# The decay sums of a gated DeltaNet scan as one bf16 product of three parts per chunk and direction

## The edit

The running sums of all heads and chunks are now made once per layer and direction: `g_sums` multiplies three copies of `gg` with the triangle, which leaves 96 rows (three copies of 8 chunks by 4 heads) of 128 sums in PSUM. VectorE splits them into three bf16 parts, whose sum is the float value: the first copy is rounded, the others have the rounded value taken off, and again for the third. `gdn` then multiplies these rows by a 0/1 pattern of heads, which gives `Mv[d]`, 96 rows by 4 heads by 128. In a step one bf16 product of 96 rows and 512 columns, whose stationary operand `selb` picks the chunk's rows, takes the place of four float32 products. The order of the inverse's pieces is left as it was.

```diff
+C_HEAD, C_LO1, C_LO2, C_SEL = 200, 204, 205, 206
...
+        selb = sb("selb", [128, 8], BF16)
...
+        g3_at = r.at
...
+        g3 = arena[:, g3_at // 2:g3_at // 2 + 384].bitcast(F32).rearrange("p (d r) -> p d r", d=2)
+        gsp = arena[:, TOP // 2:TOP // 2 + 256].rearrange("p (d c) -> p d c", d=2)
...
+        Mv = [parts0[3].buf([4, 128], BF16), parts1[2].buf([4, 128], BF16)]
...
             def g_sums(l):
                 ps = psf[5]
                 w.wait_ge(*d_tab.at("tab", 0))
-                w.wait_ge(*dve_gdn.at("gg", l))
+                w.wait_ge(*dve_gdn.at("g3", l))
                 for d in range(2):
                     pe.matmul(out=ps[:, d * 32:d * 32 + 32], lhsT=masks[:, d, :], rhs=gg[:, :, d * 4:d * 4 + 4], start=True, stop=True)
+                for d in range(2):
+                    pe.matmul(out=ps[0:96, 128 + d * 128:256 + d * 128], lhsT=g3[:, d, :],
+                              rhs=masks[:, d, :], start=True, stop=True)
                 pe.matmul(out=ps[:, 64:128], lhsT=masks[:, 0, 127:128].to_broadcast([128, 128]), rhs=gg, start=True,
                           stop=True).then_inc(*pe_gdn.up(("gc", l)))
 
@@ -662,11 +671,9 @@
                 if s_ >= 1:
                     w.wait_ge(*dve_gdn.at("Lk", l, s_ - 1, d))
                 else:
-                    w.wait_ge(*dve_gdn.at("tot", l))
-                for h in range(4):
-                    x = pe.matmul(out=ps[:, h * 128:(h + 1) * 128], lhsT=gg[:, c, d * 4 + h:d * 4 + h + 1].to_broadcast([128, 128]),
-                                  rhs=masks[:, d, :], start=(h == 0), stop=False, skip_group_check=True)
-                x.then_inc(*pe_gdn.up(("G",) + k))
+                    w.wait_ge(*dve_gdn.at("Mv", l, d))
+                pe.matmul(out=ps[:], lhsT=selb[0:96, c:c + 1].to_broadcast([96, 128]), rhs=Mv[d][0:96, :, :], start=True,
+                          stop=False, skip_group_check=True).then_inc(*pe_gdn.up(("G",) + k))
...
-                ts(gg, gg, -1.0, ALU.mult).then_inc(*dve_gdn.up(("gg", l)))
+                ts(gg, gg, -1.0, ALU.mult).then_inc(*dve_gdn.up())
+                w.wait_ge(*dve_gdn.now())
+                for d in range(2):
+                    dve.tensor_copy(out=g3[:, d, :].rearrange("p (s c h) -> p s c h", s=3, c=8),
+                                    in_=gg[:, :, d * 4:d * 4 + 4].unsqueeze(1).to_broadcast([128, 3, 8, 4])).then_inc(*dve_gdn.up(("g3", l)))
 
             def decay_sums(l):
                 w.wait_ge(*act_gdn.at("bet", l))
+                if l == 0:
+                    dve.tensor_copy(out=selb[:], in_=colp[:, C_SEL:C_SEL + 8])
+                w.wait_ge(*act_gdn.at("egl", l))
                 ts(nbet, bet.rearrange("p c (d h) -> p d c h", d=2), -1.0, ALU.mult)
-                w.wait_ge(*act_gdn.at("egl", l))
                 ts(egk[:, 0], egl[:, 0, 2:8:2, :], keep[:, 0:1], ALU.mult)
                 ts(egk[:, 1], egl[:, 1, 1:6:2, :], keep[:, 0:1], ALU.mult).then_inc(*dve_gdn.up(("egk", l)))
                 ts(ngc, psf[5][:, 0:64].rearrange("p (d c h) -> p d c h", d=2, h=4), -1.0, ALU.mult).then_inc(*dve_gdn.up(("gcum", l)))
                 w.wait_ge(*dve_gdn.now())
                 tt(gt3, psf[5][:, 64:128].rearrange("p (c d h) -> p d c h", d=2, h=4), ngc, ALU.add).then_inc(*dve_gdn.up(("tot", l)))
+                A, Gs = psf[5][0:96, 128:384].rearrange("p (d c) -> p d c", d=2), gsp[0:96]
+                dve.tensor_copy(out=Gs, in_=A).then_inc(*dve_gdn.up())
+                for lo in (C_LO1, C_LO2):
+                    w.wait_ge(*dve_gdn.now())
+                    stt(A, Gs, colp[0:96, lo:lo + 1], A, ALU.mult, ALU.add).then_inc(*dve_gdn.up())
+                    w.wait_ge(*dve_gdn.now())
+                    dve.tensor_copy(out=Gs, in_=A).then_inc(*dve_gdn.up(("gsp", l)))
...
             def gdn(l):
+                w.wait_ge(*dve_gdn.at("gsp", l))
+                w.wait_ge(*pe_c.at("c_end", l))
+                for d in range(2):
+                    tt(Mv[d][0:96], colp[0:96, C_HEAD:C_HEAD + 4].unsqueeze(2).to_broadcast([96, 4, 128]),
+                       gsp[0:96, d, :].unsqueeze(1).to_broadcast([96, 4, 128]), ALU.mult).then_inc(*dve_gdn.up(("Mv", l, d)))
...
+    for h in range(4):
+        colp[0:96, C_HEAD + h] = (r96 % 4 == h)
+    colp[0:96, C_LO1] = -(r96 >= 32).astype(np.float32)
+    colp[0:96, C_LO2] = -(r96 >= 64).astype(np.float32)
+    for k in range(8):
+        colp[0:96, C_SEL + k] = (r96 % 32 // 4 == k)
```

More of the change, by code:

```diff
@@ L105, in emit @@
     rowpd = din("rowp", [2, NROW])
-    colpd = din("colp", [128, 2 * NCOL])
+    colpd = din("colp", [128, 2 * NCOL + 14])
     bgate = din("bgate", [2, 1024])
@@ L160, in emit @@
         rowp = sb("rowpt", [128, NROW])
-        colp = sb("colpt", [128, 2 * NCOL])
+        colp = sb("colpt", [128, 2 * NCOL + 14])
         ccs = sb("ccs", [128, 8])
@@ L1918 @@
     rowp = np.zeros((L, NROW), np.float32)
-    colp = np.zeros((128, L * NCOL), np.float32)
+    colp = np.zeros((128, L * NCOL + 14), np.float32)
+    r96 = np.arange(96)
+    for h in range(4):
[4 more added lines that the diff above has]
+        colp[0:96, C_SEL + k] = (r96 % 32 // 4 == k)
     for l in range(L):
```

## What the kernel has to compute

```python
gc = jnp.cumsum(blk(g), axis=-1)
diff = gc[..., :, None] - gc[..., None, :]
decay = jnp.where(incl, jnp.exp(jnp.where(incl, diff, 0.0)), 0.0)
A = jnp.where(strict, jnp.einsum('nbhid,nbhjd->nbhij', kb, kc) * decay, 0.0)
Tinv = lax.linalg.triangular_solve(A + eye, ...)
u = Tinv @ vb
w = Tinv @ (kb * jnp.exp(gc)[..., None])
def step(S, xs):
    qi, ki, ui, wi, gi, di = xs
    v_new = ui - wi @ S
    att = jnp.einsum('bhid,bhjd->bhij', qi, ki) * di
    o = (qi * jnp.exp(gi)[..., None]) @ S + att @ v_new
    S = S * jnp.exp(gl)[..., None] + jnp.einsum('bhcd,bhce->bhde', ki * jnp.exp(gl - gi)[..., None], v_new)
    return S, o
```

## The kernel as it stood

| | before |
|---|---|
| time, median of 3 | 1588.44 us (1586.79 to 1657.88) |
| profiled execution, its own time | 1590.54 us |
| its span on the slowest core | 1588.6 us |
| TensorE (PE) busy | 1329.2 us, 84% |
| VectorE (DVE) busy | 859.5 us, 54% |
| ScalarE (ACT) busy | 715.3 us, 45% |
| GpSimd (POOL) busy | 471.1 us, 30% |
| granted TensorE clock, by core | 0.931 to 0.941 |
| float decay sums (L667), all | 38.1 us busy, 256 records |

### Its profile

The page is one execution under the profiler, slowest core; times in us unless marked ns, Lnnn a source line. Parts: engine busy times, 40 slices in busy tenths (PEclk is TensorE's granted clock), DMA queues, the critical chain, the costliest instruction groups (busy, mean ns, idle before and its releaser), DMA issues.

```text
span 1588.6 us, 35201 instructions; the slowest of 8 cores (1578.3 to 1588.6 us)
## 1 busy us (share of the span) xinstructions
PE 1329.2 (84%) x13172; PEld 823.8 (52%) x13172; DVE 859.5 (54%) x1517; ACT 715.3 (45%) x1460; POOL 471.1 (30%) x576
## 2 busy tenths in 40 slices
PE   4776699988689978699978769999887999759998
PEld 3444233556478867344444433345636788644443
DVE  1367388144646656335553768934473656552456
ACT  2467596454234443222234779936523544322220
POOL 1134101133466674200001340003336676630000
PEclk9899799989889999799999979999997999879999
DMA  9900843821000000745506007044200000053552
GB/s 185 185 22 12 106 55 44 107 28 14 14 3 16 17 2 15 120 64 70 80 1 118 20 14 89 1 58 66 28 1 15 8 11 16 16 84 63 80 80 106
DMA packets 83029, 80.73 MB, mean 51 GB/s; under 512 B 7856, under 2 KB 75440, under 8 KB 82864
## 3 DMA queue, kind: packets, MB, share of 16 engines
q0 software_dynamic: 62656, 58.04, 27.1%
q1 hardware_dynamic: 20208, 20.45, 4.4%
HBM read 125.76 MB, written 10.75 MB: 86 GB/s over the span
## 4 chain that ended last, share of the span: by engine, by line
PE 56%; DVE 16%; issue 8%; DMA 8%; ACT 7%; POOL 5%; DVEq 0%; SPq 0%; ACTq 0%; POOLq 0%
PE pp L805 8%; PE pp L449 4%; PE pp L800 4%; DVE scr L1339 4%; DVE arena L1159 4%; PE pp L715 4%; PE pp L709 3%; PE pp L578 3%; PE pp L815 3%; DMA wr<-w_in 3%; DMA x<-xin 2%; DMA wm<-w_mod 2%; PE ps L805 2%; PE pp L621 2%; DVE arena L1167 2%
## 5 line engine op out<-in xcount | busy, mean ns | idle before, releaser
L987 ACT ACTIVATE arena<-pp 128x1024 bf16<-128x1024 f32 x160 | 152.6, 1021 | 27.5 <-PE pp L531 27.0
L805 PE MATMUL pp<-hT,wr 128*128 128x512 bf16 x616 | 148.9, 385 | 3.7 <-DMA wr<-w_in 3.7
L1159 DVE TENSOR_TENSOR arena<-pp,arena 128x512 f32<-128x512 f32 (+2 forms) x125 | 81.7, 654 | 125.0 <-ACT arena L1137 120.6
L1644 POOL DMA_DIRECT2D wr<-w_in x32 | 28.3, 886 | 353.6 <-PE pp L800 90.2
L1339 DVE RECIPROCAL scr<-ps 64x512 f32<-64x512 f32 x32 | 107.4, 3355 | 32.4 <-PE ps L551 29.8
L1137 ACT ACTIVATE arena<-pp 128x512 f32<-128x512 f32 x77 | 46.0, 597 | 149.1 <-PE pp L805 149.0
L531 PE MATMUL pp<-arena 100*128 100x512 bf16 x320 | 99.2, 393 | 14.6 <-DVE brT L1159 6.9
L805 PEld LDWEIGHTS pp<-hT,wr 128*128 128x128 bf16 x616 | 60.7, 99 | 79.5 <-issue 8.8
L551 PE MATMUL ps<-arena 128*128 128x512 bf16 x320 | 97.8, 388 | 0.7 <-ACT arena L987 0.7
L1170 DVE TENSOR_REDUCE arena<-scr 128x8 f32<-128x768 f32 (+2 forms) x68 | 50.4, 741 | 71.7 <-ACT scr L1022 66.4
L1159 DVE TENSOR_TENSOR arena<-arena 128x512 f32<-128x512 f32 (+4 forms) x166 | 81.2, 508 | 7.5 <-DVE arena L1159 0.3
(11 more groups left out here) (351 smaller groups left out, 3100.4 us busy)
## 6 DMA issues: line engine op xcount, KB each, us to landing
wr<-w_in POOLq DMA_DIRECT2D x28, 1024.0 KB, 14.0
wm<-w_mod POOLq DMA_DIRECT2D x16, 512.0 KB, 7.1
wr<-w_br POOLq DMA_DIRECT2D x6, 1024.0 KB, 11.3
wr<-w_mod POOLq DMA_DIRECT2D x4, 1024.0 KB, 27.4
x<-xin SPq DMA_DIRECT2D x8, 512.0 KB, 28.7
wr<-w_o POOLq DMA_DIRECT2D x4, 1024.0 KB, 12.2
y<-x SPq DMA_DIRECT2D x8, 512.0 KB, 2.6
nckv<-arena SPq DMA_DIRECT2D x16, 128.0 KB, 1.7
```

Source lines behind the costliest of these rows:

```text
L805: x = pe.matmul(out=gl[:], lhsT=wgp[:, kc, (oc_ % 4) * 128:(oc_ % 4 + 1) * 128], rhs=hT[:, kc, hf * 512:(hf + 1) * 512], start=(kc == 0), ...
L987: act.activation(out=PT[idx % 3], in_=SP2.tile("S", l, idx)[:], func=AF.Exp, scale=SC).then_inc(*act_attn.up(("PT", l, idx)))
L1159: return dve.tensor_tensor(out=out, in0=in0, in1=in1, op=op)
```

## Timing with the edit

Run time went up by 0.61%.

The changed kernel takes 1599.49 us (median of 6 runs, 1595.68 to 1599.74) against 1590.05 us before: a ratio of 1.0061, with a 95% interval of 1.0047 to 1.0074. It is slower by 0.6%. The profiled execution took 1599.43 us, its span on the slowest core 1597.8 us.

The account below looks back on a forecast made before the run. The prediction took the chain of waits to run along TensorE, but expected full steps to be held by VectorE or GpSimd. Its terms, 3 + 4.8 - 2, gave some 6 us saved: 1583 us, range 1570 to 1592.

Parts of the forecast that it names:

- The added work: Convolution stage and first step: extra VectorE operations, two float products and a wait for two VectorE products cost 1 us per layer.
- TensorE's saving in a full step: Full scan step: two bf16 products, 0.60 us, replace decay sums of 1.79 us; about 1.2 us less TensorE work.
- 0 to 0.5 us per full step: Full scan steps: the part of TensorE's saving expected to shorten the step; some 3 us over both layers.
- The reason given: Full steps: state multiplies follow the inverse's start values, not the decay sums, so products that end earlier only wait longer.
- the row taken for it: Full step before the change: VectorE's state multiply took 1.55 us, and TensorE's next group then still stood 0.47 us.
- The second step of a layer: Scan step with no scan beside it: half-clock sums delay the inverse; gain 2.4 us per layer, 4.8 in all.
- The strongest way to a slower kernel: Scan: shifted steps make VectorE and GpSimd stretch each other more often, in twelve steps; adds some 10 us, 1598 us.

## Afterwards

### Why the prediction was wrong

The prediction was 1583 us, 6 us faster, with a range of 1570 to 1592; measured were 1599.49 us, a ratio of 1.0061. The main cause of the outcome is that the preparation of the three parts was put into the convolution stage, at a place where TensorE already waited for VectorE. There five dependent operations took 2.58 us ahead of a copy that TensorE needs, and its wait went from 2.37 to 5.02 us in the first layer and from 2.38 to 4.95 us in the second; the stages became 4.8 and 3.5 us longer, and some 3.5 us in either layer where cores with equal time at TensorE's low clock (1.2 GHz) are compared. With this preparation alone, and the scan as before, the kernel was 0.50% slower; with the split moved to the end of the stage, into idle time of VectorE, the changed kernel was only 0.20% slower.

Point by point:

- The added work was put at 1 us per layer, as an estimate for the extra VectorE operations, two float products and the first step's wait. This is the step that failed. Measured were 4.8 and 3.5 us in the convolution stage (some 3.5 us in either at equal time at the low clock) and 0.4 us in the first step. The operations were counted as if VectorE had room for them, which its 54% busy time suggests. But it works in order, and what counts is what TensorE waits for behind them: 2.65 us more at the split, 0.52 us more behind the copies of `gg`, and 0.4 us for the float products.
- TensorE's saving in a full step was put at about 1.2 us. It was 1.36 us in the step shown (1.79 to 0.43 us), so the price of the bf16 product was right, and slightly high.
- Of that, 0 to 0.5 us per full step was to reach the end, some 3 us in all. Measured were steps 0.2 us longer in the first layer and unchanged in the second, so no gain at all; the 0.2 us are the clock's, since the one core that did not fall to the low clock in these steps took 23.54 us against 23.52 before. The term was at the low end of its range. The reason given, that VectorE's state multiplies end last, held in the step shown (its products stood 0.25 us for VectorE already before), but the row taken for it was misread: its 0.47 us is the idle time of the weight loads, and the products themselves started 0.01 us after the ones ahead of them (539.72 and 539.73 us). In the step shown, the time from the decay sums to the second products stayed the same, 4.10 and 4.09 us, while TensorE's idle time in front of them rose from 0.25 to 1.59 us. With the state multiplies moved later in VectorE's order in both kernels, the changed kernel's full step was 1.5 us shorter than the other's (22.73 against 24.23 and 24.21 us), and 0.8 us shorter than that of the kernel before as it stands. So the saving is real, and VectorE's order hid it.
- The second step of a layer was to give 2.4 us, and gave 1.6 us. The inverse started 2.6 us sooner after the transposes, but its first products now fell into the time at the low clock and took 1.12 and 1.06 us where they had taken 0.93 and 0.63 us.
- The strongest way to a slower kernel was put at 1598 us, which is close to what was measured, but by another mechanism: more stretched state multiplies in the scan. Full steps did not get longer in the second layer, and in the first by 0.2 us each, 0.9 us in all. The number was near by accident.

The sum by what was measured: 8.2 us in the convolution stages, 0.8 in the first steps, -3.3 in the second ones, 0.8 in the full steps, and some 2.7 in what follows them in the scan (worked out from its total, +1.0 us): 9.2 us of the 9.4 us by which the medians differ. Of the 2.7 us some 1.8 us stand between the first layer's last transposes and the end of its scan. That stretch took 41.7 to 42.1 us on some cores and 43.7 to 43.8 us on others, which were longer at the low clock early in it: two of eight before, five of eight after, and six of eight with the preparation alone and the scan as before. So it does not need the new products.

What stays open is why TensorE was longer at the low clock. In the first layer's convolution stage half of the cores were at it for 13.65 us, and they took some 2 us more than the half with 6.83 us; before, no core had more than 10.24 us. The prediction has no term for it. The mean granted clock of the compared runs was 0.929 in the changed kernel and 0.936 before, 0.934 with the preparation alone, 0.932 with the split moved and 0.930 with the state multiplies later; what lowers it was not tried.

### What to carry to other kernels

An operation added to an engine that is half idle is priced by what stands behind it in that engine's order: look for the next instruction that another engine waits for, and if that engine already waits there, the whole chain counts, with its dependent gaps. Work that is prepared once can be put anywhere between its inputs and its use, so it belongs where the engine's own idle time in the trace is longer than the chain. Before work is cut on the engine that the chain of waits names, look how long the other engine's result would still be in coming; where the second chain is as long, cutting the first alone gains nothing, as in the full steps here.

### What the runs showed of the hardware

VectorE's state multiplies and GpSimd's products stretch one another. With the multiplies moved, VectorE operations of their form (128x512 float values, both inputs from SBUF) took 0.68 us where no GpSimd operation overlapped them. In one step of the kernel before, the multiply took 1.52 us beside a GpSimd product of 1.30 us, which takes 1.04 us in the median; with the multiply moved, it took 1.65 us and another GpSimd product 1.60 us, where that one takes 1.16 to 1.18 us elsewhere in the same scan. The Trainium skill, page "SBUF — State Buffer", section "SBUF: two separate sides", says that a VectorE operation with two SBUF inputs and a GpSimd operation that reads SBUF share one pair of ports, which one of them holds for its whole length while the other is blocked. These traces agree as far as they go: every multiply of 1.5 us or more overlaps a GpSimd operation (of 1.30, 1.60 and 1.62 us where shown), and with the multiply moved the GpSimd product ended at 518.68 us and the multiply at 519.24 us, 0.56 us later, as if most of it ran behind the product. So moving such a multiply did not free the time here; it got another neighbour.

The low clock also moves work instead of removing it: in the second step, the decay sums no longer filled the time at the low clock, and the products behind them did. From the first step into the second, TensorE was at it for 23.9 us before (core 6, first layer, in two parts) and for 27.3 us after without a break.
